# The last six gathered rows in two pieces, the gate's input in halves, and the late gate weights in halves

## What was changed

Rows 122 to 127 (the last six) are gathered in two pieces: first, for all six, u and the left half of v (1,536 floats), from a table laid out so; then the right halves of v (512 floats), from a second table. The right pieces are summed by TensorE behind everything else, the last row included, whose left half is still added by VectorE. The gate's input goes through scaling, transposing and splitting one half after the other, with gate matmuls of the first half ahead of the second half's transposes. The rounding and remainder of gate chunks 2 and 3 are done in halves, the remainder of both on VectorE. The ring of diagonal matrices grows from four to six, and the loads of chunks 2 and 3 wait for the last right piece. g_ple is loaded when the first piece of row 126 has landed.

```diff
@@ -129,7 +129,7 @@
 
 
 
-    ON_POOL = (C_OUT, C_OUT + 1, C_OUT + 2, C_OUT + 3, C_WQ, C_WQ + 1, C_GATE + 2)
+    ON_POOL = (C_OUT, C_OUT + 1, C_OUT + 2, C_OUT + 3, C_WQ, C_WQ + 1)
 
     def __init__(self, nc, sem, rings, src):
 
@@ -189,6 +189,26 @@
         eng.wait_ge(self.hi_done, n)
         ops, done = (self.nc.gpsimd, self.lo_done_pool) if n in self.ON_POOL else (self.nc.vector, self.lo_done)
         ops.tensor_tensor(self.part(n, 1), self.raw(n), self.part(n, 0).bitcast(F32), ALU.subtract).then_inc(done, 1)
+
+
+    HALVED = C_GATE + 2
+
+    def hi_half(self, act, n, half):
+        if half == 0:
+            self.wait_landed(act, n)
+            self.wait_free(act, n, self.places[n][1])
+        rs = slice(half * KD, (half + 1) * KD)
+        self.nc.scalar.activation(self.part(n, 0)[:, rs, :], self.raw(n)[:, rs, :], ACT.Copy).then_inc(self.hi_done, 1)
+
+    def lo_half(self, dve, n, half):
+        dve.wait_ge(self.hi_done, self.HALVED + 2 * (n - self.HALVED) + half)
+        rs = slice(half * KD, (half + 1) * KD)
+        self.nc.vector.tensor_tensor(self.part(n, 1)[:, rs, :], self.raw(n)[:, rs, :], self.part(n, 0)[:, rs, :].bitcast(F32),
+                                     ALU.subtract).then_inc(self.lo_done, 1)
+
+    def wait_lo_half(self, pe, n, half):
+        whole = [m for m in range(1, self.HALVED) if m not in self.ON_POOL]
+        pe.wait_ge(self.lo_done, len(whole) + 2 * (n - self.HALVED) + half + 1)
 
     def wait_lo(self, pe, n):
         alike = [m for m in range(1, n + 1) if (m in self.ON_POOL) == (n in self.ON_POOL)]
@@ -475,7 +495,7 @@
                 pool.wait_ge(m["xb_hi"], i + 1)
                 G.tensor_tensor(x_before[t][1], x_before_raw[t], x_before[t][0].bitcast(F32), ALU.subtract)\
                     .then_inc(m["xb_lo"], 1)
-            for n in W.ON_POOL[:-2]:
+            for n in W.ON_POOL[:-1]:
                 W.lo(pool, n)
 
         def scalar(act):
@@ -1276,13 +1296,18 @@
         over, total = sb("x_over", [P, TOPK]), sb("x_total", [P, PH])
         gate = sb("x_gate", [P, SLOTS])
         dots, acts, weight = (sb(f"x_{n}", [P, SLOTS]) for n in ("dots", "acts", "weight"))
-        DIAG = 4
+        DIAG = RING
         diag = [sb(f"x_diag{i}", [P, P]) for i in range(DIAG)]
         embed = sb("x_embed", [P, D])
 
         p_part = [t[:, 0:KP, :] for t in hT]
 
         LAST = SLOTS - 1
+
+
+
+        PARTED = SLOTS - RING
+        LEFT = D + BANK
         squares, opened, out = (rows[(LAST - 3 + i) % RING][:, 0:D] for i in range(3))
         NC_ = D // CW
         GATE_BANKS = (2, 3, 6, 7)
@@ -1294,7 +1319,7 @@
         HALF = TOPK // 2
 
         names = ("q_copied q_turned iota x_scaled turned hT_hi hT_lo summed rstd dve q_done qr_ready s_done "
-                 "s_ready dots_done geled weighed diag_ready rows_used half_used expert_ready gate_ready over_ready exped "
+                 "s_ready dots_done geled weighed diag_ready rows_used right_used right_last expert_ready gate_ready over_ready exped "
                  "p_hi p_lo e_done e_ready x2_ready gate_done opened x3_ready out_ready stored").split()
         m = {n: sem(f"x_{n}") for n in names}
         row_in = [sem(f"x_row_in{i}") for i in range(RING)]
@@ -1311,9 +1336,8 @@
                 sp.wait_ge(*done)
             sp.dma_start(embed[:, 0:KP * P], a["pT"]).then_inc(m["p_in"], 16)
 
-            sp.wait_ge(row_in[(LAST - 1) % RING], 16 * ((LAST - 1) // RING + 1))
             sp.dma_start(g_ple[:], a["g_ple"].partition_broadcast(P)).then_inc(m["g_ple_in"], 16)
-            sp.wait_ge(row_in[LAST % RING], 16 * (LAST // RING + 1))
+            sp.wait_ge(m["right_last"], 16)
             for n in range(C_GATE + 2, C_END):
                 W.load(sp, n)
             sp.dma_start(g_final[:], a["g_final"].partition_broadcast(P)).then_inc(m["final_in"], 16)
@@ -1337,10 +1361,18 @@
                 if i >= RING:
 
                     pool.wait_ge(m["rows_used"], i - RING + 1)
-                nc.gpsimd.indirect_dma_start(rows[i % RING][:], None, a["experts"],
-                                             bass.IndirectOffsetOnAxis(ap=expert[:, i:i + 1], axis=0))\
-                    .then_inc(row_in[i % RING], 16)
-            W.lo(pool, C_GATE + 2)
+                at = bass.IndirectOffsetOnAxis(ap=expert[:, i:i + 1], axis=0)
+                if i < PARTED:
+                    nc.gpsimd.indirect_dma_start(rows[i % RING][:], None, a["experts"], at).then_inc(row_in[i % RING], 16)
+                else:
+                    nc.gpsimd.indirect_dma_start(rows[i % RING][:, 0:LEFT], None, a["experts_left"], at)\
+                        .then_inc(row_in[i % RING], 16)
+            for i in range(PARTED, SLOTS):
+                if i < LAST:
+                    pool.wait_ge(m["dots_done"], i + 1)
+                at = bass.IndirectOffsetOnAxis(ap=expert[:, i:i + 1], axis=0)
+                nc.gpsimd.indirect_dma_start(rows[i % RING][:, LEFT:2 * D], None, a["experts_right"], at)\
+                    .then_inc(row_in[i % RING] if i < LAST else m["right_last"], 16)
 
         def scalar(act):
             A = nc.scalar.activation
@@ -1374,8 +1406,6 @@
                 act.wait_ge(m["geled"], i + 1)
                 act.wait_ge(m["gate_ready"], i // TOPK + 1)
                 A(weight[:, i:i + 1], gate[:, i:i + 1], ACT.Copy, scale=acts[:, i:i + 1]).then_inc(m["weighed"], 1)
-                if i == LAST:
-                    return
                 act.wait_ge(m["weighed"], i + 1)
                 if i >= DIAG:
                     act.wait_ge(m["rows_used"], i - DIAG + 1)
@@ -1411,14 +1441,14 @@
                         act.wait_ge(m["e_done"], 2)
                         A(embed[:], ps[:, 6:8, :].rearrange("p b c -> p (b c)"), ACT.Copy).then_inc(m["e_ready"], 1)
             for half in range(2):
+                cols = slice(half * BANK, (half + 1) * BANK)
                 act.wait_ge(m["turned"], half + 1)
                 A(hT[0][:, half * 4:half * 4 + 4, :].rearrange("p k t -> p (k t)"), ps[:, half, :], ACT.Copy)\
                     .then_inc(m["hT_hi"], 1)
-            W.hi(act, C_GATE + 2)
-            for half in range(2):
-                cols = slice(half * BANK, (half + 1) * BANK)
                 A(squares[:, cols], x1[:, cols], ACT.Square, accum_out=norm[:, 1, half:half + 1]).then_inc(m["summed"], 1)
-            W.hi(act, C_GATE + 3)
+            for n in range(W.HALVED, C_END):
+                for half in range(2):
+                    W.hi_half(act, n, half)
 
             act.wait_ge(m["rstd"], 1)
             A(norm[:, 1, 6:7], norm[:, 1, 5:6], ACT.Sigmoid)
@@ -1539,25 +1569,39 @@
                         TT(p_part[1].rearrange("p k t -> p (k t)"), embed[:, 0:KP * P],
                            p_part[0].rearrange("p k t -> p (k t)").bitcast(F32), ALU.subtract).then_inc(m["p_lo"], 1)
 
-            for half in range(2):
+            left, right = slice(0, BANK), slice(BANK, D)
+
+            def scale(half):
+
                 cols = slice(half * BANK, (half + 1) * BANK)
-                v = rows[LAST % RING][:, D + half * BANK:D + (half + 1) * BANK]
-                dve.wait_ge(m["rows_used"] if half else m["half_used"], LAST if half else 1)
-                steps(TT(x1[:, cols], x1[:, cols], ps[:, 4 + half, :], ALU.add))
-                dve.wait_ge(m["weighed"], SLOTS)
-                V.scalar_tensor_tensor(out=x1[:, cols], in0=v, scalar=weight[:, LAST:SLOTS], in1=x1[:, cols],
-                                       op0=ALU.mult, op1=ALU.add).then_inc(m["x2_ready"], 1)
                 dve.wait_ge(m["x2_ready"], half + 1)
-                dve.wait_ge(m["g_ple_in"], AGAIN)
                 TT(xg[:, cols], x1[:, cols], g_ple[:, cols], ALU.mult).then_inc(m["x_scaled"], 1)
-            for half in range(2):
+
+            def lo_of_turned(half):
+
                 dve.wait_ge(m["hT_hi"], half + 1)
                 ks = slice(half * 4, half * 4 + 4)
                 TT(hT[1][:, ks, :].rearrange("p k t -> p (k t)"), ps[:, half, :],
                    hT[0][:, ks, :].rearrange("p k t -> p (k t)").bitcast(F32), ALU.subtract).then_inc(m["hT_lo"], 1)
+
+            dve.wait_ge(m["rows_used"], LAST)
+            steps(TT(x1[:, left], x1[:, left], ps[:, 4, :], ALU.add))
+            dve.wait_ge(m["weighed"], SLOTS)
+            V.scalar_tensor_tensor(out=x1[:, left], in0=rows[LAST % RING][:, D:LEFT], scalar=weight[:, LAST:SLOTS],
+                                   in1=x1[:, left], op0=ALU.mult, op1=ALU.add).then_inc(m["x2_ready"], 1)
+            dve.wait_ge(m["g_ple_in"], AGAIN)
+            scale(0)
+            lo_of_turned(0)
+            dve.wait_ge(m["right_used"], 1)
+            TT(x1[:, right], x1[:, right], ps[:, 5, :], ALU.add).then_inc(m["x2_ready"], 1)
+            scale(1)
+            lo_of_turned(1)
+            for half in range(2):
+                W.lo_half(dve, W.HALVED, half)
             dve.wait_ge(m["summed"], 2)
             inverse_rms(1, 2)
```

(49 more changed lines are left out.)

## What the kernel has to compute

```python
# peer: for each token 8 heads x 16 experts of 16,384, idx and gate from top-k of product keys
a   = einsum('td,thkd->thk', h, u_table[idx])
act = gelu(a) * gate
x   = x + einsum('thk,thkd->td', act, v_table[idx])
# per-layer embedding, then the last norm
gate = sigmoid(rms_norm(x, g_ple) @ w_ple_gate)      # 1024 x 1024
x    = x + (p @ w_ple_proj) * gate
out  = rms_norm(x, g_final)
```

## Baseline

| | us |
|---|---|
| time, median of 3 runs | 689.67 (689.06 to 691.0) |
| the profiled execution's own time | 693.8 |
| its span, slowest core (core 7) | 692.0 |
| spans of the other cores | 677.1 to 689.2 |
| TensorE busy in the span | 540.4 (78%) |
| VectorE busy | 405.5 (59%) |
| ScalarE busy | 295.0 (43%) |
| GpSimd busy | 202.0 (29%) |

### Its profile

How to read it: one execution, slowest core, us unless ns; L and a number is a source line. 1 busy time by engine, 2 the same in 40 slices (tenths; PEclk the granted TensorE clock), 3 DMA queues, 4 the chain that set the end, 5 groups by cost and what they waited for, 6 DMA issues and landing times.

```text
span 692.0 us, 7126 instructions; the slowest of 8 cores (677.1 to 692.0 us)
## 1 busy us (share of the span) xinstructions
PE 540.4 (78%) x2446; PEld 358.8 (52%) x2446; DVE 405.5 (59%) x892; ACT 295.0 (43%) x632; POOL 202.0 (29%) x155
## 2 busy tenths in 40 slices
PE   6999999999999844775975866866866765966665
PEld 5998989988898842431432422422423321422244
DVE  4965486454343386747747738648638557653456
ACT  5731725442246334443534433534443443543243
POOL 0000112050007542333433433523433334343111
PEclk8999999799999976999899998998999999899988
DMA  8843133330098949999999999999999999999970
GB/s 230 291 135 132 34 133 99 121 107 18 7 310 271 311 151 308 325 347 330 340 336 330 344 334 351 322 331 345 321 340 337 332 337 325 338 342 339 339 254 31
DMA packets 33494, 178.62 MB, mean 258 GB/s; under 512 B 3745, under 2 KB 10418, under 8 KB 13362
## 3 DMA queue, kind: packets, MB, share of 16 engines
q0 software_dynamic: 18432, 134.23, 57.6%
q1 hardware_dynamic: 14882, 43.81, 19.8%
q10 hardware_dynamic: 144, 0.14, 0.1%
HBM read 177.24 MB, written 0.52 MB: 257 GB/s over the span
## 4 chain that ended last, share of the span: by engine, by line
PE 43%; DMA 36%; DVE 13%; ACT 6%; issue 2%; SPq 0%; POOL 0%; DVEq 0%; ACTq 0%
DMA x_rows<-in_experts,x_expert 32%; PE ps L1616 11%; PE ps L931 8%; PE ps L940 5%; DVE x_rows L1511 5%; PE ps L959 3%; PE ps L1129 2%; PE ps L1666 2%; PE ps L1117 2%; PE ps L1225 1%; DMA m_late_raw<-in_w_chunks 1%; DMA big_raw<-in_xT 1%; PE ps L1095 1%; PE ps L1083 1%; ACT x_diag L1382 1%
## 5 line engine op out<-in xcount | busy, mean ns | idle before, releaser
L1616 PE MATMUL ps<-x_rows,x_diag 128*128 128x512 f32 x508 | 265.5, 652 | 108.8 <-ACT x_diag L1382 108.5
L1511 DVE CUSTOM_DVE_ANT_0 x_rows<-x_rows,xg 128x1024 f32<-128x1024 f32 x128 | 155.9, 1223 | 147.7 <-DMA x_rows<-in_experts,x_expert 147.3
L1340 POOL DMA_INDIRECT x_rows<-in_experts,x_expert x128 | 147.2, 1150 | 249.8 <-PE ps L1616 242.0
L1616 PEld LDWEIGHTS ps<-x_rows,x_diag 128*128 128x128 f32 x508 | 94.2, 204 | 234.2 <-ACT x_diag L1382 159.6
L1373 ACT ACTIVATE x_acts<-x_dots,s_norm 128x1 f32<-128x1 f32 x128 | 37.7, 295 | 221.2 <-DVE x_dots L1511 220.4
L931 PE MATMUL ps<-w_H,big 128*128 128x256 f32 x320 | 64.8, 298 | 0.0
L1588 PE MATMUL ps<-big,hT 128*128 128x256 f32 x168 | 55.8, 435 | 7.2 <-POOL big L191 7.0
L931 PEld LDWEIGHTS ps<-w_H,big 128*128 128x128 f32 x320 | 53.9, 203 | 0.7 <-issue 0.6
L1382 ACT ACTIVATE x_diag<-s_ident,x_weight 128x128 f32<-128x128 f32 x127 | 51.1, 402 | 4.2
L931 PE MATMUL ps<-w_L,big 128*128 128x256 f32 x160 | 47.0, 294 | 0.0
L1588 PEld LDWEIGHTS ps<-big,hT 128*128 128x128 f32 x168 | 30.7, 219 | 27.1 <-issue 19.9
(11 more groups left out here) (292 smaller groups left out, 824.5 us busy)
## 6 DMA issues: line engine op xcount, KB each, us to landing
w_L_raw<-in_w_chunks SPq DMA_DIRECT2D x13, 1024.0 KB, 8.0
big_raw<-in_w_chunks SPq DMA_DIRECT2D x8, 1024.0 KB, 9.9
big_raw<-in_xT SPq DMA_DIRECT2D x7, 512.0 KB, 11.9
big_raw<-in_x_before SPq DMA_DIRECT2D x6, 512.0 KB, 4.4
w_H_raw<-in_w_chunks SPq DMA_DIRECT2D x3, 1024.0 KB, 10.3
m_late_raw<-in_w_chunks SPq DMA_DIRECT2D x2, 1024.0 KB, 10.0
x_rows<-in_experts,x_expert POOLq DMA_INDIRECT x128, 13.5
m_k_raw<-in_w_chunks SPq DMA_DIRECT2D x1, 1024.0 KB, 10.1
```

What stands on the lines that cost most here:

```text
L1340: nc.gpsimd.indirect_dma_start(rows[i % RING][:], None, a["experts"], bass.IndirectOffsetOnAxis(ap=expert[:, i:i + 1], axis=0))\
L1511: V.tensor_tensor_reduce(out=u, in0=u, in1=xg[:], scale=1.0, scalar=0.0, op0=ALU.mult, op1=ALU.add, accum_out=dots[:, i:i + 1]).then_inc(m ...
L1616: last = mm(ps[:, 4 + half, :], diag[i % DIAG][:], rows[i % RING][:, D + half * BANK:D + (half + 1) * BANK], start=(i == 0), stop=(i == LA ...
```

## Measured

About level: a run takes 0.48% less time than it did.

The changed kernel takes 687.07 us (median of six executions) against 689.69 us for the kernel before, measured together. The ratio is 0.9952 with an interval of [0.9933, 0.9970], a gain of 3.3 us of 689.69. Two further measurements of the same pair gave 0.9950 [0.9932, 0.9969] and 0.9953 [0.9931, 0.9975]. One execution of 719.42 us, in which the cores of one die ran at a lower granted clock, is in the median and not in the ratio.

A forecast was written before the change was run, and what follows sets the result against it. The prediction took the kernel to wait for gathered bytes until the last row lands; reordering them hides 4.7 us of right quarters (gate end 4.6 us earlier, tail unchanged): 689.67 - 4.7 = 685.0 us, range 682.5 to 688.0.

The forecast's parts named there:

- The 96 gate matmuls ran in one piece: TensorE's gate: one block from 669.91 to 683.68 us before, carried over as 13.8 us plus 1.1 us of transposes, ending 679.1 us.
- GpSimd's work is VectorE's, in halves, and ready before TensorE wants it: Late gate weights: VectorE takes over GpSimd's work in halves, the last half ready near 676.7 us, before TensorE wants it.
- The first gate matmul 0.7 us after the landing: Start of the gate on TensorE: first matmul at about 664.2 us, the last gathered bytes landing at about 663.5 us.
- the first two dozen matmuls: Start of the gate: the low clock stays for these, as before (granted 0.50 for 23 matmuls in 4.50 us).
- The left quarters of row 127 land 4.6 us before the old landing: Last row's gather: its left three quarters land near 658.5 us, as right quarters worth 4.7 us now come last.
- The last bytes land at 663.5 us: End of the gather: same bytes at 332 GB/s, so the last land about where row 127 landed before, 663.13 us.
- The way to the other side: Gather: 2 KB packets at half the rate of 8 KB, everything some 4.7 us later, about 692 us; slower 0.06.
- The tail behind the last gate matmul is unchanged: Work after the gate's last matmul: stays as long as before, so the gate's earlier end carries to the kernel's end.

## Afterwards

### Why the prediction was right and its account was not

The forecast was 685.0 us within 682.5 to 688.0, faster; measured were 687.07 us and a gain of 3.3 us where 4.7 had been summed up. All means below are over the eight cores of a profile, and "the landing" is the moment the last gathered byte is in.

**The main cause.** Before the change the time from the landing to the last multiply, 25.0 us, was set by a chain through the late gate weights (chunks 2 and 3 of the four), with TensorE's own chain close beside it. Both begin alike: the last row's dot and weight, x2 (x1 with the last row added), and its transposes, 7.3 us. Then they part. TensorE runs 96 gate matmuls, partly at 1.2 GHz. ScalarE meanwhile starts to round chunk 2 only behind its copy of the second transposed half; GpSimd makes the remainder of chunk 2 and holds up VectorE, which makes that of chunk 3 last, 17.4 us behind the landing; then come chunk 3's 24 matmuls. The timeline of before, core 7 (landing at 663.14 us), has the second chain:

```profile
669.95 0.60 ACT L1415 ACTIVATE hT<-ps 128x512 fp32r<-128x512 f32 x1 [1.91 <-PE ps L1659]
670.44 1.91 ACT L186 ACTIVATE big<-w_H_raw 128x2048 fp32r<-128x2048 f32 x1
672.43 4.61 POOL L191 TENSOR_TENSOR w_H<-w_H_raw,big 128x2048 fp32r<-128x2048 f32 x1 [23.10 <-ACT big L186]
...
680.53 0.19 PEld L1666 LDWEIGHTS ps<-w_L,hT 128*128 128x128 f32 x1 [0.19 <-DVE big L191]
```

VectorE's subtraction ends at 680.48 us (678.19 + 2.29), and TensorE's next weight load comes at 680.53 us. On each of 16 cores in two profiles the last gate matmul ends 3.18 to 3.20 us behind that remainder. In the changed kernel it ends 2.04 to 2.06 us behind the last half of it, on each of 24 cores in three profiles, and that half is made 14.1 to 14.5 us behind the landing. So the gate ends 4.1 us earlier, 16.5 instead of 20.6 us: 2.9 us because the remainder is made earlier, 1.1 us because only its last half holds TensorE up. In the first of the profiles after, 0.9 us of the 2.9 us is the earlier start of the rounding (6.4 instead of 7.3 us), and 2.0 us the shorter way through ScalarE and VectorE, without GpSimd.

TensorE must be early too, and that is what the parting does: the first gate matmul comes 2.5 instead of 6.5 us behind the landing. The parts alone show it. With the late chunks in halves and everything else as before, TensorE no longer waited for chunk 3, but its own matmuls, partly at the low clock, ended the gate at 19.7 us; 23.9 us from landing to last multiply, and a ratio of 0.9971. With the rows parted and the late chunks whole it waited 3.2 us for chunk 2, and on six of eight cores the clock then fell; 25.1 us, and a kernel 0.4% slower than before. With everything but the parting it was 24.7 and 24.1 us, with ratios of 0.9981 and 0.9968. So the main cause of the measured gain is 4.0 us off the stretch behind the landing, which the parts bring only together, less 1.1 us for a later landing. By the ratios a share of the gain, 1.3 to 2.2 us of 3.3, is there without the parting; their intervals, 1.2 us or more to each side, do not fix it. No run separates the halving from the move off GpSimd, and none takes back the larger ring of diagonal matrices or the changed load of g_ple alone.

**"The 96 gate matmuls ran in one piece": taken for TensorE's own pace, and the step that failed.** The chain of waits showed one block of 13.77 us, and the prediction carried it into the changed kernel as 13.8 us plus 1.1 us of transposes. But the block took 14.10 us on a core with the low clock for 2.0 us of it and on one with 5.1 us (granted 0.93 and 0.82): it was as long as the weights made it. In the changed kernel it took 14.0 us, transposes included, at full clock, and again ended with VectorE's remainder. A wait of 0.19 us beside 13.77 us of busy time looks like nothing; it says that two chains arrive together, and that shortening one of them alone gives little.

**GpSimd's work is VectorE's, in halves, and ready before TensorE wants it (676.7 us, 13.2 us behind the landing forecast): half right.** It did free VectorE: a Newton step of one element per partition took 2.65 us beside GpSimd and ended at 677.06 us, 0.02 us behind GpSimd's subtraction (672.43 + 4.61 = 677.04); alone it takes 0.22 us. But the last half is ready at 14.5 us, and TensorE waits for chunk 3, 0.5 to 1.2 us on every core. This accounts for the late end of the gate: 14.5 us and the 2.05 us of matmuls behind it are the 16.5 us measured. Holding the clock at 1.00 with extra matmuls brought the first gate matmul 1.1 us forward and the end only 0.2 us; there the load of chunk 2, landed 6.2 to 7.2 us behind the last gathered byte, held the rounding up.

The Trainium skill says in "Advanced Engine Details and Errata", under VectorE Performance Modes, that VectorE's second port to SBUF is shared with GpSimd, so that GpSimd's instructions and VectorE's in a two-port mode block each other; the trace agrees that one blocks the other, with 0.02 us between the end of one and the end of the other, and no run here shows in which mode the small step ran.

**The first gate matmul 0.7 us after the landing: 2.5 us.** The prediction had 664.2 against 663.5 us. TensorE sums six right quarters in its program order, three ahead of the first transposes and three behind (2.6 us for each three on core 0 at full clock), and on five cores at the low clock for part of them. The clock fell earlier than before: whole rows kept it at 1.00 from row 121's dot to the landing on 15 of 16 cores, and with one matmul instead of two per row it fell to 0.50 some 9 to 14 us after row 121's dot in the profile after. By then it had risen again for the gate, which ran at 1.00 on all eight cores. So the low clock of "the first two dozen matmuls" was wrong as well, in the kernel's favour, and the two misses partly cancel: the gate starts 1.8 us late and its block is 0.9 us shorter than summed. That part of the forecast is luck.

The Trainium skill says in "TensorE: Matmul & The Clock Gate", Part 1, that TensorE's clock is throttled by default and that activity releases it; the trace agrees in that the matmuls of the right quarters now fill the gap that lay ahead of the gate matmuls, and the clock is at 1.00 when these begin.

**"The left quarters of row 127 land 4.6 us before the old landing": right.** The dot of row 127 started 25.1 to 25.6 us behind row 122's issue in three profiles, 29.6 and 29.3 us before, so 4.1 us as a mean.

**"The last bytes land at 663.5 us", 0.4 us later than before: mis-sized.** The means are 1.1 us later (29.5 to 30.6). The term assumed that the landing is set by bytes alone. With the last pieces of 0.26 MB the DMA engines were 0.60 busy, at 191 GB/s, in the last 4.7 us on core 0, where the sum had 332 GB/s. With the last piece issued 1.5 us sooner the engines were fuller in the last 8 us (0.80 against 0.65 on core 2), and the landing did not come forward; what sets it was not found. The way to the other side, everything 4.7 us later and 692 us, did not come.

**"The tail behind the last gate matmul is unchanged": right.** 4.41 us before, 4.58 us after as a mean, 0.2 us more.

In sum: with the landing as the origin the forecast put the end of the gate 15.6 us behind it, and 16.5 us was measured (20.6 before), and the landing came 1.1 instead of 0.4 us later. These two misses of 0.9 and 0.7 us, and the 0.2 us of the tail, are the difference between the 4.7 us summed up and the 2.9 us of the traces; the measured times gave 3.3 us, within their interval.

### What to carry to other kernels

A busy block that comes out equally long on cores with different clocks is not bound by its own engine: compare the same block across cores before calling it that, and look at what is ready just as its last part begins. When two chains end together, price a change by the shorter gain of the two, and expect each half of it to be worth less alone. A wait that a change opens in TensorE can cost twice, as itself (3.2 us here) and by the low clock that followed it on six of eight cores. A last transfer cut into smaller pieces hides work, but here it landed 1.1 us later; count that against the gain.

### What the runs showed of the hardware that was not expected

- VectorE can stand still for the rest of a GpSimd tensor operation: an instruction of one element per partition took 2.65 us instead of 0.22 us, and with chunk 2 back on GpSimd another took 4.43 us instead of 0.16 us and ended within 0.01 us of GpSimd's. Not every instruction is held: in the kernel before, on core 7, five small ones with a single tensor as input (a TENSOR_REDUCE and four TENSOR_SCALAR) ran beside the same GpSimd operation in 0.14 to 0.15 us each.
- With one float32 matmul of 128x512 for each of the last gathered rows, where there had been two, the granted clock fell from 1.00 to 0.50 on all eight cores before the last landing; a second one for rows 122 to 125 kept it at 1.00 on all eight.
- On 16 of 16 cores before and 24 of 24 after, the end of the gate follows VectorE's last remainder at a fixed distance (3.18 to 3.20 us, then 2.04 to 2.06 us), although the low clock held for very different parts of the block on the cores before (granted 0.82 to 1.00).
- The last gathered piece of 0.26 MB needed 4.0 us from its issue at 656.73 us to its landing at 660.71 us, with the DMA engines 0.60 busy.
